# A mixer's gating stage: five blocks between barriers against one block that works by token chunks

### Which function is being tuned?

```python
def s5_mix(u, h_re, h_im, ...):
    ...
    y = y.reshape(bsz, t, B_WIDTH) + d * uf          # 512 features
    z = jax.nn.gelu(y)
    out = z * jax.nn.sigmoid(z @ w_glu + b_glu)      # w_glu is 512 x 512
    return out, s_r[:, -1], s_i[:, -1]
```

### Which lines change?

One block, `stage_glu`, replaces the states' block, the Gelu block, `stage_split`, `stage_linear` and the multiplying block. SyncE first fetches all four weight tiles (256 KB each, a buffer for each), then stores the states' rows. ScalarE makes Gelu and high parts of chunk 0, the high parts of the four weight tiles, Gelu and high parts of chunks 1 and 2, and then the twelve sigmoids. VectorE makes the low parts, then multiplies group by group (128 x 344) behind the sigmoids. TensorE goes chunk by chunk, in each through the four output tiles, with six PSUM banks. The recycling of semaphores moves behind the whole.

```diff
-def stage_s5_states(k, s):
+def stage_glu(k, s, uT):
...
+        sig = k.sb(st, "sig", [P, 4, TA])
+        zs = Split(k, st, "glu_in", [P, 4, TA])
+        raw = k.sb(st, "glu_raw", [P, 4, 4, P])
+        w = Split(k, st, "glu_w", [P, 4, 4, P])
...
+        groups = [(m, c) for c in range(NCH) for m in range(4)]
         with nc.Block() as block:
+            @block.sync
+            def _(sp):
+                for m in range(4):
+                    sp.dma_start(raw[:, m, :, :], tile_rows(k.i["s5_w_glu"][0], m * P)).then_inc(s_in[m], 16)
+                sp.wait_ge(s_c, 1)
...
+                sp.wait_ge(s_w, 64)
+
             @block.tensor
             def _(pe):
...
                 pe.transpose(k.ps[:, 1, P:2 * P], h[:, P:2 * P], k.ident[:, :]).then_inc(s_tr, 1)
+                for j, (m, c) in enumerate(groups):
+                    pe.wait_ge(s_wlo, m + 1)
+                    pe.wait_ge(s_lo, 4 * c + 4)
+                    if j >= 6:
+                        pe.wait_ge(s_out, j - 5)
+                    split_product(pe, k.ps[:, 2 + j % 6, 0:CH], lambda a: w.hi[:, m, a, :], lambda a: w.lo[:, m, a, :],
+                                  lambda a: zs.hi[:, a, chunk(c)], lambda a: zs.lo[:, a, chunk(c)], 4).then_inc(s_prod, 1)
+
+            @block.scalar
+            def _(act):
+                for c in range(NCH):
+                    for a in range(4):
+                        act.activation(uT[:, a, chunk(c)], uT[:, a, chunk(c)], ACT.Gelu_apprx_tanh).then_inc(s_gelu, 1)
+                    for a in range(4):
+                        act.wait_ge(s_gelu, 4 * c + a + 1)
+                        act.copy(zs.hi[:, a, chunk(c)], uT[:, a, chunk(c)]).then_inc(s_hi, 1)
+                    if c == 0:
+                        for m in range(4):
+                            act.wait_ge(s_in[m], 16)
+                            act.copy(w.hi[:, m, :, :], raw[:, m, :, :]).then_inc(s_whi, 1)
+                for j, (m, c) in enumerate(groups):
+                    act.wait_ge(s_prod, j + 1)
+                    act.activation(sig[:, m, chunk(c)], k.ps[:, 2 + j % 6, 0:CH], ACT.Sigmoid,
+                                   bias=k.cols[:, C_BGLU + m:C_BGLU + m + 1]).then_inc(s_out, 1)
+
+            @block.gpsimd
+            def _(pool):
+                for m in range(4):
+                    pool.wait_ge(s_whi, m + 1)
+                    pool.tensor_tensor(w.lo[:, m, :, :], raw[:, m, :, :], w.hi[:, m, :, :].bitcast(F32),
+                                       ALU.subtract).then_inc(s_wlo, 1)
 
             @block.vector
             def _(dve):
                 dve.wait_ge(s_tr, 1)
...
+                for c in range(NCH):
+                    for a in range(4):
+                        dve.wait_ge(s_hi, 4 * c + a + 1)
+                        dve.tensor_tensor(zs.lo[:, a, chunk(c)], uT[:, a, chunk(c)], zs.hi[:, a, chunk(c)].bitcast(F32),
+                                          ALU.subtract).then_inc(s_lo, 1)
+                for j, (m, c) in enumerate(groups):
+                    dve.wait_ge(s_out, j + 1)
+                    dve.tensor_tensor(uT[:, m, chunk(c)], uT[:, m, chunk(c)], sig[:, m, chunk(c)], ALU.mult)
 
 
 def s5(k, s, uT, cin, posb, kc, vc):
 
-    nc = k.nc
     stage_s5_compress(k, s, uT, cin, posb, kc, vc)
-    stage_s5_states(k, s)
+    stage_glu(k, s, uT)
     k.recycle()
-    with ExitStack() as st:
-        sig = k.sb(st, "sig", [P, 4, TA])
-        with nc.Block() as block:
-            @block.scalar
-            def _(act):
-                for m in range(4):
-                    act.activation(uT[:, m, :], uT[:, m, :], ACT.Gelu_apprx_tanh)
-        zs = Split(k, st, "glu_in", [P, 4, TA])
-        first = FirstWeights(k, st, [tile_rows(k.i["s5_w_glu"][0], m * P) for m in range(2)], 4)
-        stage_split(k, zs, [uT[:, m, :] for m in range(4)], first)
-        stage_linear(k, k.i["s5_w_glu"][0], 4, [(m * P, P) for m in range(4)], zs,
-                     lambda m, c, ps: nc.scalar.activation(sig[:, m, c * CH:(c + 1) * CH], ps, ACT.Sigmoid,
-                                                           bias=k.cols[:, C_BGLU + m:C_BGLU + m + 1]), first)
-        with nc.Block() as block:
-            @block.vector
-            def _(dve):
-                for m in range(4):
-                    dve.tensor_tensor(uT[:, m, :], uT[:, m, :], sig[:, m, :], ALU.mult)
```

More of the change, by code:

```diff
@@ L2941, in stage_s5_states @@
         hs = k.sb(st, "hs_rows", [P, 2, P])
+        sig = k.sb(st, "sig", [P, 4, TA])
+        zs = Split(k, st, "glu_in", [P, 4, TA])
+        raw = k.sb(st, "glu_raw", [P, 4, 4, P])
+        w = Split(k, st, "glu_w", [P, 4, 4, P])
         s_tr, s_c, s_w = k.sem("fin_psum"), k.sem("fin_out"), k.sem("fin_stored")
+        s_in = [k.sem(f"glu_weights_in{m}") for m in range(4)]
+        s_whi, s_wlo, s_gelu, s_hi, s_lo, s_prod, s_out = (k.sem(x) for x in (
+            "glu_weights_high", "glu_weights_low", "glu_gelu", "glu_high", "glu_low", "glu_product", "glu_sigmoid"))
+        groups = [(m, c) for c in range(NCH) for m in range(4)]
         with nc.Block() as block:
+            @block.sync
[3 more added lines that the diff above has]
+                sp.wait_ge(s_c, 1)
+                for n, part in enumerate(("re", "im")):
+                    cs = slice(n * NS, (n + 1) * NS)
+                    sp.dma_start(o[f"s5_{part}_prompt"][0, 0], fp[:, cs]).then_inc(s_w, 16)
+                    dst = o[f"s5_{part}_sample"][0].rearrange("b g p -> (b g) p").rearrange("(a r) p -> r a p", r=P)
+                    sp.dma_start(dst, hs[:, :, cs]).then_inc(s_w, 16)
+                sp.wait_ge(s_w, 64)
             @block.tensor
```

### Where does the old version spend its time?

One profiled execution on the slowest core, in us unless ns is written; L12 is line 12 of the kernel. 1 busy time (PEld: TensorE's weight loads), 2 busy tenths in 40 slices (PEclk: granted clock), 3 DMA queues, 4 the chain that ended last, 5 costly groups with the idle time before them and its releaser, 6 DMA issues. The chain is left out here.

```text
span 3030.7 us, 51943 instructions
## 1 busy us (share of the span) xinstructions
PE 2835.4 (94%) x20661; PEld 2705.6 (89%) x20661; DVE 1921.7 (63%) x3639; ACT 1123.6 (37%) x2051; POOL 1268.1 (42%) x1009
## 2 busy tenths in 40 slices
PE   7998889589999899999999999989999999999998
PEld 6998888468998599999999999968899999999998
DVE  4417675277776436877777776247736877777774
ACT  4213444455554134322223234146744322223232
POOL 1114444112111136655566564233136655566561
PEclk9998999778999889999999999989999999999999
DMA  5314453212000621111111111010021111111112
GB/s 171 99 63 130 137 165 102 45 57 105 2 1 17 263 74 43 42 57 53 46 43 57 56 42 56 30 44 15 1 74 42 43 56 56 43 43 56 57 43 72
DMA packets 173186, 197.04 MB, mean 65 GB/s; under 512 B 55124, under 2 KB 157646, under 8 KB 166399
## 3 DMA queue, kind: packets, MB, share of 16 engines
q1 hardware_dynamic: 165851, 143.19, 15.9%
q0 software_dynamic: 6912, 50.33, 4.7%
q10 hardware_dynamic: 184, 0.20, 0.0%
HBM read 176.64 MB, written 24.42 MB: 66 GB/s over the span
## 5 line engine op out<-in xcount | busy, mean ns | idle before, releaser
L775 POOL TENSOR_TENSOR w_lo<-w_raw,w_hi 128x512 fp32r<-128x512 f32 x356 | 511.3, 1437 | 744.8 <-ACT w_hi L1088 744.8
L1088 ACT CAST w_hi<-w_raw 128x512 fp32r<-128x512 f32 x356 | 220.0, 620 | 777.7 <-PE ps L856 758.2
L854 PE MATMUL ps<-xf_hi,w_hi 128*128 128x256 f32 (+2 forms) x1712 | 500.4, 292 | 6.0 <-DVE hbuf L1376 2.7
L855 PE MATMUL ps<-xf_lo,w_hi 128*128 128x256 f32 (+2 forms) x1712 | 497.9, 291 | 0.0
L856 PE MATMUL ps<-xf_hi,w_lo 128*128 128x256 f32 (+2 forms) x1712 | 497.8, 291 | 0.0
L854 PEld LDWEIGHTS ps<-xf_hi,w_hi 128*128 128x128 f32 x1712 | 322.2, 188 | 8.4 <-issue 5.3
L855 PEld LDWEIGHTS ps<-xf_lo,w_hi 128*128 128x128 f32 x1712 | 322.1, 188 | 0.7 <-issue 0.7
L856 PEld LDWEIGHTS ps<-xf_hi,w_lo 128*128 128x128 f32 x1712 | 322.3, 188 | 0.0
L854 PE MATMUL ps<-hid_hi,w_hi 128*128 128x344 f32 x960 | 309.6, 322 | 6.4 <-DVE hT L1396 6.2
L856 PE MATMUL ps<-hid_hi,w_lo 128*128 128x344 f32 x960 | 307.8, 321 | 0.0
L855 PE MATMUL ps<-hid_lo,w_hi 128*128 128x344 f32 x960 | 307.2, 320 | 0.0
(11 more groups left out here) (621 smaller groups left out, 6984.6 us busy)
## 6 DMA issues: line engine op xcount, KB each, us to landing
w_raw<-in_ffn_w_up_dram SPq DMA_DIRECT2D x22, 1024.0 KB, 5.3
w_raw<-in_ffn_w_gate_dram SPq DMA_DIRECT2D x22, 1024.0 KB, 5.3
w_raw<-in_ffn_w_down_dram SPq DMA_DIRECT2D x22, 1024.0 KB, 5.0
w_raw<-in_a_w_in_dram SPq DMA_DIRECT2D x14, 512.0 KB, 4.0
w_raw<-in_c_w_in_dram SPq DMA_DIRECT2D x5, 1024.0 KB, 5.4
residual<-hT SPq DMA_DIRECT2D x1, 4128.0 KB, 13.3
hT<-residual SPq DMA_DIRECT2D x1, 4128.0 KB, 16.4
xt<-in_x_prompt_dram SPq DMA_DIRECT2D x8, 512.0 KB, 8.5
```

The lines of the kernel that those rows point to most:

```text
L775: pool.tensor_tensor(split(w_lo, n), whole(n), split(w_hi, n).bitcast(F32), ALU.subtract).then_inc(s_wlo, 1)
L854: pe.matmul(psum, hi, x_hi, start=begin, stop=False, skip_group_check=joined)
L855: pe.matmul(psum, hi, x_lo, start=False, stop=False, skip_group_check=joined)
L1088: act.copy(split(w_hi, n), whole(n)).then_inc(s_whi, 1)
```

### How fast was the old version?

| | us |
|---|---|
| measured, median of 3 runs (lowest, highest) | 3034.27 (3029.31, 3035.03) |
| profiled execution: its own time / its span | 3032.5 / 3030.7 |
| TensorE matmul busy (PE) | 2835.4, 94% of the span |
| VectorE (DVE) / ScalarE (ACT) / GpSimd (POOL) busy | 1921.7 / 1123.6 / 1268.1 |

### What happened to the run time?

New time over old: 0.9949, so faster.

| | before | after |
|---|---|---|
| measured, median of 4 runs (lowest, highest), us | 3031.97 (3029.31, 3035.03) | 3013.70 (3012.17, 3017.20) |
| span of the profiled execution, us | 3030.7 | 3010.4 |
| PE / DVE / ACT / POOL busy, us | 2835.4 / 1921.7 / 1123.6 / 1268.1 | 2832.1 / 1926.2 / 1125.0 / 1266.7 |

The ratio after to before is 0.9949, with a 95% interval of 0.9936 to 0.9961: 15.5 us less by the ratio (11.8 to 19.4); the medians lie 18.3 us apart. No engine's busy time changed by more than 5 us; what went is time between pieces of work.

A forecast was written before the change was run, and what follows sets the result against it. A serial chain of small blocks, not one engine, was taken to bound this stretch; with TensorE starting at 544.4 and pacing to 569.2, the next stage starts at 571.3 instead of 588.2, 16.9 us less: 3017 us, range 3010 to 3024.

The forecast's parts named there:

- Start of the products: Ahead of the gate's products: weights land at 542 to 543, chunk 0 takes 3.5 us; TensorE starts at 544.4 instead of 557.6.
- TensorE paces the middle: Gate's products: sigmoids start at 552.5, before TensorE needs a seventh bank (about 558); TensorE paces, 24.8 us to 569.2.
- The end: Behind the products: last sigmoid 0.55, last product 0.45, block's end with semaphore clearing about 1 us; next stage at 571.3.
- the first term: The stretch up to TensorE's first product of the gate, forecast to start at 544.4 instead of 557.6.
- Counter-case: Next stages run at lower granted clock or wait for transfers, give back over 17 us, ending about 3036 us; slower 0.01.

### Why was the prediction right, and where its terms were off?

The forecast was 3017 us (3010 to 3024) by 16.9 us less in this one stage; measured are 3013.7 us (15.5 us less by the ratio, 18.3 by the medians), and 17.2 us less in the stage by the two traces (49.9 to 32.7 us). The stage runs from the states' first matmul to the next stage's first work. The main cause of the gain is work taken off a serial chain ahead of and behind the products, which themselves take 25 us before and after. Three parts, each measured by undoing it alone in the changed kernel, lengthen the stage by 5.5, 6.1 and 4.4 us, all together by 15.8 us. About 1.4 of these are costs that the kernel before did not have (1.1 us of a lengthened GpSimd operation, 0.4 us of products that ran longer at half clock), so that by estimate some 14.3 of the 17.2 us are the overlap:

| what was undone | stage, us | first product behind the stage's start, us | whole kernel, us |
|---|---|---|---|
| nothing (the kernel after) | 32.7 | 5.2 | 3013.70 |
| states' rows in a block of their own, semaphores recycled behind it | 38.2 | 11.8 | 3018.33 |
| Gelu, high and low parts over whole tiles ahead of the first product | 38.8 | 10.7 | 3022.10 |
| multiplication of whole tiles behind the last sigmoid | 37.2 | 5.2 | 3018.65 |
| all three | 48.5 | 17.5 | 3032.25 |
| (weights' loads moved behind the rows' stores) | 36.7 | 9.2 | 3015.08, one run |
| (the kernel before the change) | 49.9 | 19.3 | 3031.97 |

The whole kernel's medians move the same way, by 4.6, 8.4, 5.0 and 18.6 us against the kernel after; from one trace to another the time behind the stage differs by up to 6.4 us, so the stage is the finer measure.

- *Start of the products.* The prediction let TensorE start 6.1 us behind the block's start instead of 19.3; it was 5.2 us. The term was sized 0.9 us too large: Gelu and high parts of a chunk took 3.0 us up to the first cast of weights (1.63 and 1.60, overlapping), not 3.5, and the first weights were in SBUF when ScalarE came to them, 3.1 us behind their issue. The forecast's own pieces (chunk to 541.9, cast 0.61, low part 1.28) add up to 543.8, not 544.4; the 544.4 comes out only with weights that land at 542.5, 4.2 us behind their issue. The weights were there in time only because SyncE issues them ahead of the rows' stores: with the loads behind the stores the first product came 9.2 us behind the start and the stage took 36.7 us.
- *TensorE paces the middle.* Forecast 24.8 us, measured 25.0. The first sigmoid was to start 14.2 us behind the block's start and started after 14.1 (549.08 - 534.97), before TensorE, with six PSUM banks to fill, had to wait for one. That agreement is luck in part: each chunk of Gelu and high parts was 0.3 to 0.5 us shorter than its 3.5, while the four casts of weights took 3.6 us instead of 2.4, since two of them waited 0.15 and 0.98 us for their loads.
- *The end.* Forecast about 2.1 us behind the last product for sigmoid, multiplication and recycling; the trace has 2.45 us from the start of the last sigmoid. The block's end with the recycling took 1.35 us, not the 1 us that the forecast put without a row; 1.1 us of that went when the recycling stood ahead of the gate instead. The sum came out within 0.3 us because the first term was 0.9 us too long while the products (0.2) and the end (0.35) were too short: that closeness is luck, the mechanism is not.
- *Counter-case.* The case that later stages give the 17 us back did not happen: from the stage's end to the kernel's end 2442.7 us after, 2442.5 before. A difference of a few us would not show, as that rest lay between 2440.5 and 2446.9 us over seven traces.
- *Why the traces differ by 20.3 us and not by 17.2.* The stage begins at 535.0 us after and at 538.3 before, though nothing ahead of it was changed. In five further kernels, identical up to there, it began at 537.4, 535.3, 538.0, 539.2 and 536.1 us, so the 3.3 us lie in the scatter between executions. Of the 3.3 us between 3017 and 3013.7, 2.3 are the starting point: the median of the kernel before was 3034.27 us when the forecast was made and 3031.97 us with a fourth run. The remaining microsecond is inside this scatter.
- *Fewer blocks by themselves* are worth little: with the three parts undone, but the gate still one block and its weights all fetched at its start, 1.4 us of the stage stay saved (about 3 by estimate, without the lengthened GpSimd operation and the longer half clock) and the kernel's time does not move (ratio to the kernel before 0.9999, 0.9989 to 1.0009).

### What carries over to other kernels?

Where several small blocks follow one another and no engine is busy for more than half of the time, look at what the slowest engine waits for at its first instruction, and let the smallest piece of input reach it: one chunk through the whole chain instead of all chunks through each step. Do the same behind its last instruction. Merging the blocks is what permits the overlap here, but it is the overlap that gains: one block with the old order inside, the stores still ahead of it, gained almost nothing. Once the chain is short, the place of a load among an engine's transfers can set the start, so issue loads that start the chain ahead of stores that nothing on the path waits for; in this kernel the other order cost 4.0 us of the stage.

### What did the runs show of the hardware?

The first low part of the weights on GpSimd (128x512, two inputs in SBUF) takes about 1.28 us alone, but 2.35 us when it is issued while VectorE subtracts whole tiles (128x1032, 1.23 us each, two inputs in SBUF): both kernels with whole tiles ahead of the products show it (2352 and 2354 ns), and it put 0.8 us more on the path than the sum of the single durations. The chunks of 344 columns stretched it at most to 1417 ns. The Trainium skill's page "SBUF — State Buffer", section "Who interferes with whom", says that a VectorE instruction with two SBUF inputs contends with a GpSimd instruction that reads SBUF, and that the port pair they share is an exclusive lock. The trace agrees, and it shows a wait rather than slow work: in each overlapping pair one operation keeps its length and the other is lengthened by nearly the overlap. With whole tiles both started at 543.59 and VectorE's ran to 544.82 at its usual 1.23 us; GpSimd took 1.07 us longer. Where one clearly started later, it was that one, whichever engine it was on. In the kernel after, overlaps of 0.29 us (GpSimd later) and 0.25 us (VectorE later) cost the later one 0.14 and 0.13 us. In the kernel with the multiplication behind the last sigmoid VectorE came later, and its low part of a chunk took 0.92 us instead of 0.50, over an overlap of 0.54 us, while GpSimd kept its 1.27:

```profile
545.52 1.27 POOL L3000 TENSOR_TENSOR glu_w_lo<-glu_raw,glu_w_hi 128x512 fp32r<-128x512 f32 x1
546.25 0.92 DVE L3011 TENSOR_TENSOR glu_in_lo<-uT,glu_in_hi 128x344 fp32r<-128x344 f32 x1 [4.30 <-ACT glu_in_hi L2986]
```

TensorE idled 17.6 us ahead of the first product before the change and 3.5 us after it, and yet the products began at half clock in both (granted clock 0.50 for 3.9 and 4.4 us). The clock stood at 0.50 over the whole stretch from the states' matmuls to the first product in both, so closing the gap this far gave nothing back. Over the seven kernels the products ran at half clock for 3.9 to 5.9 us before the clock rose, and took from 24.8 us (with 3.9) to 25.7 us (with 5.9) up to the last sigmoid: an effect of up to 0.9 us on stages that are compared here to a few tenths.
